# Memory attention: probabilities scaled by GpSimd, turned by plain transposes, one maximum instruction for two heads, a later low part

**Profiler page.** How to read it: one execution, slowest core, us unless ns; L and a number is a source line. 1 busy time by engine, 2 the same in 40 slices (tenths; PEclk the granted TensorE clock), 3 DMA queues, 4 the chain that set the end, 5 groups by cost and what they waited for, 6 DMA issues and landing times. The chain is left out here.

```text
span 1618.1 us, 20712 instructions
## 1 busy us (share of the span) xinstructions
PE 1550.6 (96%) x7882; PEld 1270.7 (79%) x7882; DVE 813.6 (50%) x1634; ACT 659.8 (41%) x1369; POOL 223.0 (14%) x138
## 2 busy tenths in 40 slices
PE   7999999989899999989999999999988999999997
PEld 6888777777787889878878877777767888888886
DVE  3323288756734566546534476746566333333224
ACT  4222355565423377534225644563245322322122
POOL 0000022155300012200012233222100000000000
PEclk9999999999999999999999999989999999999999
DMA  5232211111332431123421212113220323232232
GB/s 210 91 105 91 92 60 47 52 52 43 115 96 74 143 88 51 40 79 124 148 70 65 92 66 65 41 60 97 91 66 27 104 92 104 91 98 97 94 102 78
DMA packets 39777, 137.60 MB, mean 85 GB/s; under 512 B 4928, under 2 KB 5312, under 8 KB 39552
## 3 DMA queue, kind: packets, MB, share of 16 engines
q1 hardware_dynamic: 33984, 123.75, 23.2%
q10 hardware_dynamic: 5696, 12.55, 2.6%
HBM read 128.02 MB, written 2.10 MB: 80 GB/s over the span
## 5 line engine op out<-in xcount | busy, mean ns | idle before, releaser
L213 ACT ACTIVATE cut_hi<-raw 128x1024 fp32r<-128x1024 f32 x228 | 241.7, 1060 | 605.3 <-PE ps L230 596.4
L230 PE MATMUL ps<-h_hi,cut_hi 128*128 128x512 f32 (+1 forms) x1120 | 449.8, 402 | 9.9 <-DVE arena L1233 6.2
L218 DVE TENSOR_TENSOR cut_lo<-raw,cut_hi 128x1024 fp32r<-128x1024 f32 x172 | 211.5, 1230 | 462.8 <-ACT cut_hi L213 461.0
L232 PE MATMUL ps<-h_hi,cut_lo 128*128 128x512 f32 (+1 forms) x1120 | 436.3, 390 | 0.0
L231 PE MATMUL ps<-h_lo,cut_hi 128*128 128x512 f32 (+1 forms) x1120 | 436.1, 389 | 0.0
L230 PEld LDWEIGHTS ps<-h_hi,cut_hi 128*128 128x128 f32 x1120 | 211.5, 189 | 74.5 <-issue 21.9
L232 PEld LDWEIGHTS ps<-h_hi,cut_lo 128*128 128x128 f32 x1120 | 211.2, 189 | 45.0
L231 PEld LDWEIGHTS ps<-h_lo,cut_hi 128*128 128x128 f32 x1120 | 211.6, 189 | 37.2
L218 POOL TENSOR_TENSOR cut_lo<-raw,cut_hi 128x1024 fp32r<-128x1024 f32 x56 | 134.9, 2409 | 646.7 <-ACT cut_hi L213 646.7
L230 PE MATMUL ps<-cut_hi,h_hi 128*128 128x512 f32 (+1 forms) x304 | 117.6, 387 | 7.5 <-DVE cut_lo L218 7.5
L232 PE MATMUL ps<-cut_hi,h_lo 128*128 128x512 f32 (+1 forms) x304 | 116.7, 384 | 0.0
(11 more groups left out here) (348 smaller groups left out, 2199.3 us busy)
## 6 DMA issues: line engine op xcount, KB each, us to landing
raw<-weights SPq DMA_DIRECT2D x228, 512.0 KB, 3.3
scr<-scr ACTq DMA_DIRECT2D x34, 64.0 KB, 3.6
x<-x_in SPq DMA_DIRECT2D x4, 512.0 KB, 6.5
x<-x_in ACTq DMA_DIRECT2D x1, 2048.0 KB, 7.8
q_stack<-qT_lo ACTq DMA_DIRECT2D x16, 128.0 KB, 2.3
out<-x SPq DMA_DIRECT2D x4, 512.0 KB, 2.6
consts<-tables ACTq DMA_DIRECT2D x1, 1732.0 KB, 7.8
big_row<-big_in ACTq DMA_DIRECT2D x2, 512.0 KB, 6.7
```

What stands on the lines that cost most here:

```text
L213: act.activation(cut_hi[:, u % CUT, :], raw[:, u % RAW, :], ACT.Copy).then_inc(hi_ready, 1)
L218: eng.tensor_tensor(cut_lo[:, u % CUT, :], raw[:, u % RAW, :], cut_hi[:, u % CUT, :].bitcast(F32), ALU.subtract).then_inc(lo_ready, 1)
L230: a = pe.matmul(out, left[0], right[0], start=start, stop=False)
L232: return a, pe.matmul(out, left[1], right[0], start=False, stop=stop)
```

**Starting point.**

- time, median of 3: 1620.81 us (1620.72 to 1620.91)
- the profiled execution: its time, its span: 1619.69 us, 1618.1 us
- TensorE busy over the span: 1550.6 us (96%)
- VectorE, ScalarE, GpSimd busy: 813.6, 659.8, 223.0 us
- granted TensorE clock, 1204 to 1250 us: 1.00
- scores of pairs 2, 3, 4, 5, 6, 7 begin on TensorE at: 1209.40, 1212.51, 1215.31, 1217.93, 1220.54, 1225.39 us
- TensorE's wait for VectorE before the turn of pair 4: 2.20 us
- GpSimd busy between 1204 and 1234 us: 0.00 us

**Task.**

```python
def _memory_attention(h, mem, g_q, g_kv, w_q, w_kv, w_o):
    B, S, _ = h.shape
    M = mem.shape[1]
    q = (_rmsnorm(h, g_q) @ w_q).reshape(B, S, MEM_HEADS, MEM_HEAD_DIM)
    kv = (_rmsnorm(mem, g_kv) @ w_kv).reshape(B, M, 2, MEM_HEADS, MEM_HEAD_DIM)
    s = jnp.einsum('bshd,bmhd->bhsm', q, kv[:, :, 0]).astype(jnp.float32) * MEM_HEAD_DIM ** -0.5
    pr = jax.nn.softmax(s, axis=-1)
    o = jnp.einsum('bhsm,bmhd->bshd', pr.astype(h.dtype), kv[:, :, 1])
    return o.reshape(B, S, MEM_HEADS * MEM_HEAD_DIM) @ w_o
```

**Patch.** GpSimd, idle in this stage, multiplies the exponentials of a pair (128x512) in place by the reciprocal sums, read with a broadcast. VectorE no longer makes a diagonal matrix. TensorE turns the scaled probabilities by transposes with the identity. VectorE takes the negated maxima of a pair's two heads in one instruction. The low part of the output weight's second unit is made in step 6 in place of step 4.

```diff
--- before.py
+++ after.py
@@ -3012,6 +3012,10 @@
             def score(self, i, m):
                 return ps[:, (i % 2) * 2 + m, 0:2 * P]
 
+            def scores(self, i):
+                a = (i % 2) * 2
+                return ps[:, a:a + 2, 0:2 * P]
+
             def prob(self, i, m):
                 a = ((i % 4) * 2 + m) * 256
                 return scr[:, a:a + 256]
@@ -3019,10 +3023,6 @@
             def pT(self, i):
                 a = 2048 + (i % 2) * 512
                 return scr[:, a:a + 512]
-
-            def diagonal(self, i):
-                a = 3072 + (i % 2) * 256
-                return scr[:, a:a + 256].rearrange("p (m q) -> p m q", m=2)
 
             def stat(self, first, i, m=None):
                 a = first + 2 * (i % 4)
@@ -3064,15 +3064,14 @@
                         next(filler, None)
                     if 2 <= step < self.n + 2:
                         i = step - 2
-                        pe.wait_ge(self.expd, i + 1)
                         pe.wait_ge(self.weighed, i + 1)
                         if i:
                             pe.wait_ge(*self.copied(i - 1))
                         for m in range(2):
                             for b in range(2):
                                 at_t = (2 * m + b) * P
-                                last = pe.matmul(ps[:, 4, at_t:at_t + P], self.prob(i, m)[:, b * P:(b + 1) * P],
-                                                 self.diagonal(i)[:, m, :], start=True, stop=True)
+                                last = pe.transpose(ps[:, 4, at_t:at_t + P], self.prob(i, m)[:, b * P:(b + 1) * P],
+                                                    ident)
                         last.then_inc(self.turned, 1)
                     if 3 <= step < self.n + 3:
                         i = step - 3
@@ -3120,6 +3119,14 @@
                     if step == NT:
                         cut_high(act, self.u0 + 1)
 
+            def pool(self, pool):
+                for i in range(self.n):
+                    pool.wait_ge(self.chain, i + 1)
+                    a = (i % 4) * 512
+                    probs = scr[:, a:a + 512].rearrange("p (m q) -> p m q", m=2)
+                    pool.tensor_tensor(probs, probs, self.stat(316, i).unsqueeze(2).broadcast_to([P, 2, 2 * P]),
+                                       ALU.mult).then_inc(self.weighed, 1)
+
             def widen(self, dve):
                 dve.memset(v_flat, 0.0).then_inc(self.v_ready, 1)
                 dve.wait_ge(self.v_ready, 1)
@@ -3142,9 +3149,8 @@
                     if step < self.n:
                         i = step
                         dve.wait_ge(self.scored, i + 1)
-                        for m in range(2):
-                            last = dve.tensor_reduce(self.stat(300, i, m), self.score(i, m), AXX, ALU.max, negate=True)
-                        last.then_inc(self.maxed, 1)
+                        dve.tensor_reduce(self.stat(300, i), self.scores(i), AXX, ALU.max, negate=True)\
+                           .then_inc(self.maxed, 1)
                     if step in (0, 3):
                         next(weights)
                     if step == 1:
@@ -3153,12 +3159,6 @@
                         i = step - 1
                         dve.wait_ge(self.expd, i + 1)
                         dve.reciprocal(self.stat(316, i), self.stat(308, i)).then_inc(self.chain, 1)
-                        if i >= 2:
-                            dve.wait_ge(self.turned, i - 1)
-                        dve.wait_ge(self.chain, i + 1)
-                        dve.tensor_tensor(self.diagonal(i), ident.unsqueeze(1).broadcast_to([P, 2, P]),
-                                          self.stat(316, i).unsqueeze(2).broadcast_to([P, 2, P]), ALU.mult)\
-                           .then_inc(self.weighed, 1)
                     if 2 <= step < self.n + 2 and step % 2:
                         i = step - 2
                         dve.wait_ge(self.turned, i + 1)
@@ -3170,7 +3170,7 @@
                         dve.wait_ge(self.hi_out, i + 1)
                         dve.tensor_tensor(self.out(i, 1), ps[:, 5, 0:P], self.out(i, 0).bitcast(F32), ALU.subtract)\
                            .then_inc(self.lo_out, 1)
-                    if step == NT:
+                    if step == NT + 2:
                         cut_low(dve, self.u0 + 1)
                     if step == self.n + 1:
                         self.add(dve, 0)
```

**Estimate beforehand.** TensorE was taken to bound the stage. Removing 2.2 us of gap, 3.4 us of turns and 0.6 us, against 2.3 us before the seventh turn and about 1 us of stalls, left 2.9 us: 1617.8 us, range 1615.8 to 1620.2 us.

**Effect.** Change in run time: -0.33%.

The changed kernel took 1615.3 us (median of 6, 1613.12 to 1617.46) beside 1620.86 us for the kernel before (median of 6); the ratio is 0.9967, 95% interval 0.9955 to 0.9979, so it is between 2.1 and 4.5 thousandths faster. The profiled execution took 1613.12 us and its span is 1611.5 us, 6.6 us under the span of before. Not all of that belongs to the change. Here are the weight loads of TensorE in the kernel after, from the timeline: start us, us, line, count, idle before and its releaser. L3060 loads for scores, L3073 for turns (the transposes of the probabilities), L3086 for values.

A forecast was written before the change was run, and what follows sets the result against it.

The forecast's parts named there:

- 2.2 us for a gap: TensorE's 2.20 us gap in one step, while VectorE makes the low part, goes when that is made two steps later.
- 3.4 us for turns: Eight turns on TensorE: four transposes take about 0.45 us against 0.9, saving some 0.4 us each, 3.4 us in all.
- 0.6 us for copies: Behind the first turns, the copies start sooner, which removes 0.6 us.
- 2.3 us before the seventh turn: TensorE waits about 2.3 us there, mostly VectorE's 1.23 us low part and GpSimd's 1.4 us, with no score filling its queue.
- 1 us of stalls: GpSimd's slower scaling exceeds the slack at the faster pace: 0.6 us of stall in two or three steps, about 1 us.
- TensorE bounds the stage: In the stage where the change acts, TensorE is the limit, at 2.6 us for an undisturbed step.
- all of it reaches the end: All that follows waits for this stage, so the 2.9 us gain reaches the kernel's end whole.
- GpSimd takes 1.3 to 1.4 us: Each 128x512 multiply on GpSimd takes 1.3 to 1.4 us, where VectorE built the diagonal in 0.42 us.
- Slower at 2.0 to 2.3 us for a multiply: GpSimd multiplies this long make every turn wait some 0.9 us, ending at 1624.5 us; chance of over 0.2% slower 0.05.

**Why the prediction was wrong.**

Three words are used here. A pair is a token tile with two heads, and the kernel works on eight of them one after another. A turn transposes a pair's probabilities on TensorE. The low part is VectorE's instruction of 1.22 us that cuts the second half of the output weight; the kernel before has it in step 4, ahead of what the fifth turn needs, the changed one in step 6.

The main cause of the measured gain is TensorE's own work. The stage (here from the loads of the third pair's scores to those of the last pair's values, 27.78 us before and 23.35 us after) is bound by TensorE, and turning the probabilities of a pair by four transposes holds it for 0.39 us where four f32 matmuls with a diagonal held it for 0.89 us. With f32 matmuls alone put back in place of the transposes, 3.03 us of the stage's 4.43 us came back (26.38 us against 23.35 us). The second cause is the low part: moved alone in the kernel before, it took 1.27 us off the stage (26.51 us), and put back alone in the changed kernel, it added 1.62 us (24.97 us). What is left for GpSimd's multiply and the joint maxima is 0.13 us: they pay only because they let the turn be a plain transpose.

The forecast was 1617.8 us with a range down to 1615.8 us; measured was 1615.3 us, below it. It was added up as 2.2 us for a gap, 3.4 us for turns and 0.6 us for copies, less 2.3 us before the seventh turn and 1 us of stalls. That makes 2.9 us, or 1617.9 us. Point by point:

- *TensorE bounds the stage, the gap of 2.2 us goes, all of it reaches the end.* Right. The fifth turn began 2.23 us sooner after its scores, and everything behind the stage kept its length, 373.3 us from the next norm's transposes to the end.
- *A cheap turn saves 0.4 us, 3.4 us in all.* Right in kind, somewhat small. Adding up the eight turns by starts gives 3.9 us. I had 0.45 us for four transposes, half of a row of eight loads that took 0.86 us to the end of its last one; what counts is the distance to the next operation's first load, 0.39 us against 0.89 us.
- *GpSimd takes 1.3 to 1.4 us, stalls two or three steps by 0.6 us, and the seventh turn waits about 2.3 us.* This is the step that failed. The multiply measured 1.04 us in all eight cases. Only the third turn waited longer for it, by 0.35 us, in place of 1 us of stalls (two or three stalls of 0.6 us would even be 1.2 to 1.8 us). The seventh turn waited 1.69 us in place of 2.3 us, and I subtracted the whole 2.3 us although 0.33 us of wait stood there before: the wait grew by 1.35 us. With the low part one step later still, that wait was 0.69 us and the stage 22.38 us. So 1.0 us of it was VectorE's queue, as forecast in kind, and about 0.36 us was GpSimd. The two terms together were 3.3 us in the sum and 1.7 us in the trace.
- *0.6 us from a sooner start of the copies behind the first turns.* No row stood behind this term, and it is not there: from the third scores to the first turn both kernels take 1.9 us, and the wait of 0.52 us before the second turn stands in both.
- *Slower at 2.0 to 2.3 us for a multiply.* With GpSimd's multiply done twice (2.08 us for a pair) the stage took 28.34 us, 0.56 us longer than before's. So this danger was real, but its price smaller than the 1624.5 us that I gave it; 1.6 us of that stage was a lower granted clock.

Why 1.04 us and not 1.3 to 1.4? I had taken the medians of two GpSimd lines: an add of two full operands (1.29 us) and a multiply by a broadcast operand (L1523, 1.42 us, its six cases from 1.04 to 2.03 us). The second is of the same kind as the new multiply, so its spread needed a reason. The timeline of the kernel before shows one (start us, us, engine, line; L1526 is another multiply of that kind, median 1.04 us):

```profile
358.44 2.08 DVE L1544 TENSOR_TENSOR arena<-arena,scr 128x1024 f32<-128x1024 f32 x1 [3.27 <-ACT arena L1507]
359.40 2.03 POOL L1523 TENSOR_TENSOR arena<-arena,small 128x512 f32<-128x512 f32 x1
...
367.70 1.05 POOL L1523 TENSOR_TENSOR arena<-arena,small 128x512 f32<-128x512 f32 x1
...
392.15 1.04 POOL L1523 TENSOR_TENSOR arena<-arena,small 128x512 f32<-128x512 f32 x1
392.94 1.32 DVE L1544 TENSOR_TENSOR arena<-arena,scr 128x1024 f32<-128x1024 f32 x1 [2.97 <-ACT arena L1507]
393.15 2.02 POOL L1526 TENSOR_TENSOR arena<-arena,rows 128x512 f32<-128x512 f32 x1
```

The four long cases of L1523 (1.34, 1.50, 2.03 and 2.03 us) and the two of L1526 (1.49 and 2.02 us) all began while VectorE was inside an operation whose operands both lie in SBUF; the other two cases of L1523 and the other six of L1526 did not, and took 1.04 or 1.05 us. In the changed stage VectorE's operations beside GpSimd read PSUM or are short reciprocals (its low part fell between two multiplies), and all eight multiplies took 1.04 us. This is read from the timelines; no run varied it alone.

The sum by the trace: 2.23 us gap, 3.89 us turns, less 0.35 and 1.35 us of new waits, is 4.42 us; measured in the stage were 4.43 us. That alone would put the time at 1616.4 us, inside the range. By medians the gain was 5.6 us, and the last 1.1 us, which carry it below the range, stand in no row of the stage. The interval of the ratio, 2.1 to 4.5 thousandths or 3.4 to 7.3 us, holds 4.4 us, and the changed kernel measured once more gave the same medians within 0.2 us. The first profiled execution of the changed kernel showed 2.1 us more ahead of the stage, in instructions that both kernels share, and a second one did not (first scores at 1203.38 us against 1203.57 us before). Whether these 1.1 us are anything but spread is not settled by these runs.

**What to carry to other kernels.**

If a matmul with a diagonal matrix both scales and turns, price it against a plain transpose plus a scaling on an idle engine: on the bound engine it cost eight weight loads and 0.89 us for a turn in place of four and 0.39 us, while GpSimd's scaling and the joint maxima together changed the stage by only 0.13 us. Place an engine's side work (here a 1.22 us cut) behind the instructions that the next turn of the pipeline needs, and count everything that stands behind it in that queue, the copies too. Price an engine's operation not by the median of a line whose cases spread from 1.04 to 2.03 us, but by the single cases that match it in operation, operand form and what the other engines do beside it.

**What the runs showed of the hardware.**

The price of a turn went with the number of instructions and not with their printed length. A transpose's matmul has a median of 273 ns in the view of its line and an f32 matmul's 275 ns, yet four transposes take 0.39 us from start to start and four f32 matmuls 0.89 us: the latter show as two weight loads each, and the loads follow each other about every 0.1 us. The Trainium skill, "TensorE: Matmul & The Clock Gate", Part 4: PE-mode transpose, gives about 275 ns for a 128x128 bf16 transpose in a kernel's context; from that figure I estimate 1.1 us for four one after another. These transposes are f32; the trace has nearly the same duration for one (273 ns) and shows that they overlap.

The granted clock did not follow the longest wait. In the run with GpSimd's multiply done twice TensorE waited 2.51 us before the seventh turn, and then the clock averaged 0.59 and 0.56 over two stretches of 2 us. In the changed kernel with its low part back in step 4 TensorE waited 2.93 us before the fifth turn, and the clock stayed at 1.00. Here are the stretches of that second run; each row has the stretch and its length in us, busy us of PE, PEld, DVE, ACT and POOL, then the granted clock, DMA share and GB/s:

```profile
1218.60:1221.80 3.20, 0.72 (x5) 0.30 (x4) 3.03 (x6) 1.42 (x6) 1.04 (x1) 1.00 0.25 92
1221.80:1223.00 1.20, 1.16 (x10) 1.16 (x11) 0.33 (x2) 0.46 (x1) 0.80 (x1) 1.00 0.50 191
1223.00:1226.00 3.00, 2.51 (x20) 1.87 (x18) 1.79 (x5) 1.78 (x8) 1.29 (x2) 1.00 0.00 0
```

Before the fall, the run with the doubled multiply had shorter waits of 0.5 to 1.1 us at each of the first six turns. What of this made the difference was not tried.
